# Reordering the first slab of a gated attention and pooling block: attention ahead of fold and pooling, smaller weight loads, three doubled buffers

**Trace summary.** The page is one execution under the profiler, slowest core; times in us unless marked ns, Lnnn a source line. Parts: engine busy times, 40 slices in busy tenths (PEclk is TensorE's granted clock), DMA queues, the critical chain, the costliest instruction groups (busy, mean ns, idle before and its releaser), DMA issues.

```text
span 481.2 us, 7247 instructions; the slowest of 8 cores (476.5 to 481.2 us)
## 1 busy us (share of the span) xinstructions
PE 408.3 (85%) x2296; PEld 199.0 (41%) x2296; DVE 242.8 (50%) x349; ACT 186.4 (39%) x303; POOL 161.7 (34%) x213
## 2 busy tenths in 40 slices
PE   0177588974999999897999998997999988999893
PEld 0143454432444444443444444443444443444341
DVE  1343556674366663456575744475454545623235
ACT  4134454532447332453475424434243323321111
POOL 3345344423135612235225423233414251222301
PEclk9998699987899999998999999998999999999987
DMA  7999999992004000112603001116000001340004
GB/s 224 234 219 165 158 232 237 159 166 49 0 1 167 9 2 0 46 71 95 228 3 130 1 2 41 49 45 250 13 2 1 0 1 44 138 170 0 1 0 175
DMA packets 15909, 42.45 MB, mean 88 GB/s; under 512 B 1408, under 2 KB 2048, under 8 KB 15872
## 3 DMA queue, kind: packets, MB, share of 16 engines
q0 software_dynamic: 6800, 13.24, 17.8%
q1 hardware_dynamic: 9072, 28.75, 17.2%
HBM read 46.84 MB, written 8.39 MB: 115 GB/s over the span
## 4 chain that ended last, share of the span: by engine, by line
PE 66%; DVE 10%; issue 9%; ACT 6%; DMA 4%; POOL 4%; DVEq 1%; ACTq 0%; POOLq 0%; SPq 0%
PE ps L570 37%; PE ps L698 8%; PE ps L684 5%; PE ps L673 5%; PE ps L582 4%; DMA sb_w_kv<-w_in_l 3%; PE ps L633 2%; DVE sb_xb L958 2%; ACT sb_ts L750 2%; DVE sb_sz L937 2%; DVE sb_qg L857 1%; ACT sb_ts L749 1%; PE ps L649 1%; PE ps L595 1%; POOL sb_st_rs L472 1%
## 5 line engine op out<-in xcount | busy, mean ns | idle before, releaser
L570 PE MATMUL ps<-sb_hT,sb_w_g 128*128 128x512 bf16 x512 | 118.6, 380 | 0.0
L543 POOL TENSOR_TENSOR sb_mT<-sb_sg 128x512 bf16<-128x512 f32 x32 | 42.3, 1323 | 141.0 <-DVE sb_sg L951 141.0
L570 PEld LDWEIGHTS ps<-sb_hT,sb_w_g 128*128 128x128 bf16 x512 | 49.7, 98 | 58.6 <-issue 2.1
L698 PE MATMUL ps<-sb_w_out,sb_mT 128*128 128x512 bf16 x256 | 60.4, 387 | 6.8 <-POOL sb_mT L543 4.1
L787 ACT ACTIVATE sb_sg<-ps 128x512 f32<-128x512 f32 x32 | 19.1, 596 | 74.9 <-POOL sb_mT L543 65.3
L947 DVE SCALAR_TENSOR_TENSOR sb_sg<-sb_sg,ps 128x512 f32<-128x512 f32 x32 | 21.9, 683 | 49.2 <-PE ps L673 49.2
L921 DVE TENSOR_TENSOR sb_PT<-sb_PT,sb_msk 128x1024 bf16<-128x1024 bf16 x32 | 26.6, 832 | 29.9 <-ACT sb_PT L773 29.7
L698 PEld LDWEIGHTS ps<-sb_w_out,sb_mT 128*128 128x128 bf16 x256 | 24.8, 99 | 35.8 <-issue 9.8
L570 PE MATMUL ps<-sb_hT,sb_w_pz 128*128 128x512 bf16 x128 | 34.3, 417 | 5.6 <-DVE sb_qg L857 5.4
L800 ACT ACTIVATE sb_sg<-sb_xb 128x1024 bf16<-128x1024 f32 x16 | 16.9, 1057 | 54.6 <-DVE sb_xb L958 54.6
L469 POOL TENSOR_SCALAR sb_st_rs<-sb_st_ss 128x1 f32<-128x1 f32 x33 | 6.8, 206 | 92.7 <-ACT sb_sg L800 63.7
(11 more groups left out here) (83 smaller groups left out, 554.1 us busy)
## 6 DMA issues: line engine op xcount, KB each, us to landing
sb_xb<-x_c SPq DMA_DIRECT2D x32, 512.0 KB, 6.7
out_c<-sb_xb SPq DMA_DIRECT2D x16, 512.0 KB, 2.9
sb_w_g<-w_in_l POOLq DMA_DIRECT2D x8, 512.0 KB, 37.4
sb_w_out<-w_out_l POOLq DMA_DIRECT2D x1, 2048.0 KB, 45.2
sb_cs<-cosT SPq DMA_DIRECT2D x4, 256.0 KB, 6.3
sb_sn<-sinT SPq DMA_DIRECT2D x4, 256.0 KB, 7.7
sb_w_q<-w_in_l POOLq DMA_DIRECT2D x1, 1024.0 KB, 21.9
sb_w_out<-w_puT_l POOLq DMA_DIRECT2D x1, 1024.0 KB, 24.8
```

The lines of the kernel that those rows point to most:

```text
L543: e.tensor_tensor(out=mT[:, st[2], :], in0=sg0[:, :], in1=sg1[:, :], op=ALU.add).then_inc(sem("pool_m"), 1)
L570: mm = e.matmul(bank(bankof[st], n), lhsT=wt[:, kc, :], rhs=hT[s % 2][:, kc, 0:n], start=(kc == 0), stop=(kc == 7))
L698: mm = e.matmul(bank(y + half), lhsT=mT[:, kc, t * 128:(t + 1) * 128], rhs=w_out[:, kc, half * 512:(half + 1) * 512], start=(kc == 0), sto ...
```

**Timings so far.**

| | before |
|---|---|
| median of 3 runs (lowest to highest) | 481.69 us (480.45 to 481.76) |
| the profiled execution's own time | 482.77 us |
| its span, slowest core (all cores) | 481.2 us (476.5 to 481.2) |
| TensorE matmul busy | 408.3 us, 85% |
| VectorE / ScalarE / GpSimd busy | 50% / 39% / 34% |
| mean granted TensorE clock, slowest core | 0.955 |

**Computes.**

```python
h = rms_norm(x, norm_gain)                     # x: (2, 8192, 1024) float32
pool_u, pool_z, q, k, v, attn_z, gate_logits = split(h @ w_in)
pooled = trailing_means(pool_u, (2, 4, 8, 16)) - pool_u          # 4 groups of 128 channels
pooled = einsum('bsgc,gcd->bsgd', pooled, pool_w) * pool_scale
pool_branch = (pooled * silu(pool_z)) @ w_branch_pool
o = sliding_window_gqa_with_sinks(rope(q), rope(k), v, sinks)    # window 128, 8 query heads, 2 kv heads
attn_branch = (o * silu(attn_z)) @ w_branch_attn
g = sigmoid(gate_logits)
x = x + (g[0] * pool_branch + g[1] * attn_branch) @ w_out
return rms_norm(x, final_gain)
```

**Patch.** Slab 0 and the loads are put in another order:

- Identity and constants are loaded from ScalarE's queue, and a small Exp runs there before the constants land.
- Weight loads become steps of their own (LW), not tied to a tile's statistic. Key/value weights are first. Query, attention gate and branch weights are loaded in halves with a semaphore each; the query weights have a new layout.
- All transposes of slab 0 stand one tile behind their copies, ahead of the value chunks. The halo's transposed tile has a place of its own (in mT) and no longer shares slab 1's.
- Slab 1's rows are loaded after half of the attention gate weights have landed.
- After the queries of slab 0 comes its attention (att), interleaved with the transposes and values of slab 1 (slab1); then slab 1's key, the fold, the halo's history; then slab 0's pooling, interleaved with slab 1's queries and the first two merge gate chunks (pool, qk, gates).
- pu, sz and spz have two buffers each. The scratch that descriptors of GpSimd's queue get is set to 8192.

```diff
+    pl.add("LT", 0)
     pl.add("LX", HALO, 0)
-    pl.add("LT", 0)
+    pl.add("LW", "kv")
+    head = (0, 0), (0, 1), (0, 2), (0, 3), (HALO, 0)
+    loads = {0: ("q0",), 1: (), 2: ("q1",), 3: ("z0", "z1"), 4: ("puT", "pz")}
+    for n, tile in enumerate(head):
+        pl.add("SQ", *tile)
+        pl.add("CP", *tile)
+        for name in loads[n]:
+            pl.add("LW", name)
+        if n > 0:
+            chunk("TR", *head[n - 1])
+    for t in range(NT):
+        pl.add("LX", 1, t)
     for t in range(2):
-        pl.add("SQ", 0, t)
-        pl.add("CP", 0, t)
-    for t in range(NT):
-        chunk("TR", 0, t)
-        nxt = (0, t + 2) if t < 2 else ((HALO, 0) if t == 2 else None)
-        if nxt is not None:
-            pl.add("SQ", *nxt)
-            pl.add("CP", *nxt)
-        if t > 0:
-            chunk("V", 0, t - 1)
-    g1 = a1(1)
+        chunk("V", 0, t)
     pl.one("QK", 0, 4)
+    for t in range(2, NT):
+        chunk("V", 0, t)
     chunk("TR", HALO, 0)
-    chunk("V", 0, 3)
-    next(g1)
+    pl.one("QK", 0, 0)
+    qa(0, 4)
     pl.one("QK", HALO, 4)
-    qa(0, 4)
+    qa(0, 0)
     chunk("V", HALO, 0)
-    pl.one("QK", 0, 0)
+    pl.one("QK", 0, 1)
     qa(HALO, 4)
-    for c in range(1, 4):
+    for c in range(2, 4):
         pl.one("QK", 0, c)
         qa(0, c - 1)
+    qa(0, 3)
+    pl.add("LT", 1)
...
+    drive([att(0), slab1()])
+    pl.one("QK", 1, 4)
+    chunk("V", 1, 3)
     for kc in range(8):
         chunk("FA" if kc % 2 == 0 else "FB", 0, kc)
         if kc == 3:
-            qa(0, 3)
+            qa(1, 4)
+    for oc in (4, 5):
+        pl.add("LW", "g", oc)
+    pl.add("LW", "b1")
+    for oc in (6, 7):
+        pl.add("LW", "g", oc)
+    pl.add("LW", "out")
     for g in range(4):
         chunk("HP", HALO, g)
-    next(g1)
-    chunk("PU", 0, 0)
-    next(g1)
-    pl.add("PF", 0, 0)
-    drive([b(0), chain(g1, a2(1))])
...
+    drive([pool(0), qk(1), gates()])
     chunk("PU", 1, 0)
     pl.add("PF", 1, 0)
```

```diff
+    def att(s):
+        pl.give(pl.two("S", s, 0, 0))
+        pl.give(pl.two("S", s, 0, 1))
+        chunk("Z", s, 0)
+        yield
+        for t in range(NT):
+            pv = pl.two("PV", s, t, 0)
+            if t < 3:
+                pl.give(pl.two("S", s, t + 1, 0))
+            yield
+            pl.add("PV1", s, t)
+            pl.add("FD", s, t)
+            pl.give(pv)
+            if t < 3:
+                pl.give(pl.two("S", s, t + 1, 1))
+                chunk("Z", s, t + 1)
+            yield
+            if t > 0:
+                chunk("FT", s, t - 1)
+            yield
+        chunk("FT", s, 3)
+        yield
+    def pool(s):
+        chunk("PU", s, 0)
+        yield
+        for g in range(4):
+            if g < 3:
+                chunk("PU", s, g + 1)
+            yield
+            pl.add("PF", s, g)
+            pz(s, g)
+            yield
+    def slab1():
+        yield
+        for t in range(NT):
+            pl.add("SQ", 1, t)
+            pl.add("CP", 1, t)
+            pl.add("LW", "g", t)
+            if t == 1:
+                pl.add("LW", "b0")
+            if t > 1:
+                chunk("V", 1, t - 2)
+            yield
+            if t > 0:
+                chunk("TR", 1, t - 1)
+            yield
+            yield
+        chunk("V", 1, 2)
+        yield
+        chunk("TR", 1, 3)
+        yield
...
+                        if st == ("LX", 1, 0):
+                            e.wait_ge(sem("w_z0"), 16)
...
-                        if nth[st] > 1:
-                            e.wait_ge(sem("dve_go"), nth[st] - 1)
-                        e.activation(out=sz[:, :], in_=bank(bankof[st]), func=AF.Tanh, scale=0.5).then_inc(sem("act_sz"), 1)
+                        if nth[st] > 2:
+                            e.wait_ge(sem("dve_go"), nth[st] - 2)
+                        e.activation(out=sz[nth[st] % 2][:, :], in_=bank(bankof[st]), func=AF.Tanh, scale=0.5).then_inc(sem("act_sz"), 1)
```

More of the change, by code:

```diff
@@ L253, in make_plan, with qk, gates @@
         if kc == 3:
-            qa(0, 3)
+            qa(1, 4)
[5 more added lines that the diff above has]
+    pl.add("LW", "out")
     for g in range(4):
         chunk("HP", HALO, g)
-    next(g1)
-    chunk("PU", 0, 0)
-    next(g1)
-    pl.add("PF", 0, 0)
-    drive([b(0), chain(g1, a2(1))])
+    def qk(s):
+        for c in range(4):
+            pl.one("QK", s, c)
+            if c > 0:
+                qa(s, c - 1)
+            yield
+        qa(s, 3)
+        yield
+    m0 = m(0)
+    def gates():
+        for _ in range(6):
+            yield
+        next(m0)
+        yield
+        next(m0)
+        yield
+    drive([pool(0), qk(1), gates()])
     chunk("PU", 1, 0)
@@ L266, in make_plan @@
             ga = a1(s + 2)
-            drive([b(s + 1), m(s)], ga)
+            drive([b(s + 1), m0 if s == 0 else m(s)], ga)
             drive([chain(ga, a2(s + 2)), o(s)])
@@ L276, in build_program @@
 def build_program():
-    nc = bass.Bass("TRN2", target_bir_lowering=False)
+    nc = bass.Bass("TRN2", target_bir_lowering=False, dynamic_dma_scratch_size=8192)
     def din(name, shape):
@@ L314, in build_program @@
         w_pu = sb("w_pu", [128, 8, 512], BF16)
-        w_q = sb("w_q", [128, 8, 512], BF16)
+        w_q = sb("w_q", [128, 4, 8, 128], BF16)
         w_z = sb("w_z", [128, 8, 512], BF16)
@@ L338, in build_program @@
         vA = sb("vA", [128, 9, 2, 65], BF16)
-        sz = sb("sz", [128, 512], F32)
+        sz = [sb(f"sz{i}", [128, 512], F32) for i in range(2)]
         PT = [sb(f"PT{i}", [128, 2, 4, 128], BF16) for i in range(2)]
@@ L342, in build_program @@
         qg = [sb(f"qg{i}", [128, 4, W], BF16) for i in range(2)]
-        pu = sb("pu", [128, 16 + W], F32)
+        pu = [sb(f"pu{i}", [128, 16 + W], F32) for i in range(2)]
         pA = sb("pA", [128, 16 + W], F32)
@@ L348, in build_program @@
         pooled = sb("pooled", [128, W], F32)
-        spz = sb("spz", [128, W], F32)
+        spz = [sb(f"spz{i}", [128, W], F32) for i in range(2)]
         gpT = [sb(f"gpT{i}", [128, 4, W], BF16) for i in range(2)]
@@ L353, in build_program @@
         mT = sb("mT", [128, 8, W], BF16)
+        hTh = mT[:, 4:6, :].rearrange("p a b -> p (a b)").rearrange("p (k t) -> p k t", k=8)
         mstage = gpT[1][:, 0:2, :].rearrange("p a b -> p (a b)").bitcast(F32)[:, 0:384]
@@ L381, in build_program, with h_of @@
             xprev[st] = xorder[n - NX] if n >= NX else None
+        cp_no, cps = {}, {True: 0, False: 0}
+        for st in pl.steps:
+            if st[0] == "CP":
+                cps[st[1] <= 0] += 1
+                cp_no[st] = cps[st[1] <= 0]
+        def h_of(s):
+            return hTh if s == HALO else hT[s % 2]
         def tile_no(s, t):
@@ L389, in xs_wait @@
         def xs_wait(e, s, t):
[L390 to L393, removed]
+            e.wait_ge(sem("dve_xs" if s <= 0 else "act_xs"), cp_no[("CP", s, t)])
         def kslot(s, t):
@@ L482, in _ @@
                         rstd(stat[st], "act_ss", nth[st])
[L483 to L487, removed]
+                    elif k == "LW":
+                        if s == "kv":
+                            wload(w_kv.rearrange("p a b -> p (a b)"), w_in_d[:, IN_KV:IN_KV + 2048], "kv")
+                        elif s in ("q0", "q1"):
+                            c = 2 * int(s[1])
+                            wload(w_q[:, c:c + 2, :, :].rearrange("p a b c -> p (a b c)"),
+                                  w_in_d[:, IN_Q + 1024 * c:IN_Q + 1024 * (c + 2)], s)
+                        elif s in ("z0", "z1"):
+                            c = 4 * int(s[1])
+                            wload(w_z[:, c:c + 4, :].rearrange("p a b -> p (a b)"),
+                                  w_in_d[:, IN_Z + 512 * c:IN_Z + 512 * (c + 4)], s)
+                        elif s == "puT":
@@ L488, in _ @@
                             wload(pw, pw_d[:, :, :], "pw")
                             wload(puT, puT_d[:, :, :], "puT")
[L490 to L502, removed]
+                        elif s == "pz":
+                            wload(w_pz.rearrange("p a b -> p (a b)"), w_in_d[:, IN_PZ:IN_PZ + 4096], "pz")
+                        elif s in ("b0", "b1"):
+                            c = 4 * int(s[1])
+                            wload(w_bp[:, c:c + 4, :, :].rearrange("p a b c -> p (a b c)"),
+                                  w_bp_d[:, c:c + 4, :, :].rearrange("p a b c -> p (a b c)"), "bp%d" % (c // 4))
+                            wload(w_ba[:, c:c + 4, :, :].rearrange("p a b c -> p (a b c)"),
+                                  w_ba_d[:, c:c + 4, :, :].rearrange("p a b c -> p (a b c)"), "ba%d" % (c // 4))
+                        elif s == "g":
+                            oc = st[2]
+                            wload(w_g[:, oc, :, :, :].rearrange("p a b c -> p (a b c)"),
+                                  w_in_d[:, IN_G + 2048 * oc:IN_G + 2048 * (oc + 1)], f"g{oc}")
+                        elif s == "out":
+                            e.wait_ge(sem("pe_fa"), 4)
```

(72 more changed lines are left out.)

5 lines of the change are left out of this document (removed).

**Effect.** New time over old: 1.0247, so slower.

| | before | after |
|---|---|---|
| median (lowest to highest) | 481.73 us (480.45 to 481.89), 4 runs | 493.25 us (492.45 to 494.33), 4 runs |
| ratio after / before | | 1.0247, 95% interval 1.0217 to 1.0276 |
| the profiled execution's own time | 482.77 us | 492.45 us |
| its span, slowest core (all cores) | 481.2 us (476.5 to 481.2) | 490.9 us (487.1 to 490.9) |
| start of slab 1's first pooling chunk | 118.5 us | 131.4 us |

The account below looks back on a forecast made before the run. The bound was taken to be the head before slab 1's pooling at 118.5 us, with TensorE idle 46.8 us. Sum: 481.7 - 20.5 (earlier pooling) - 3.5 (gate chunks) + 3 (clock) = about 461 us, range 453 to 473.

Parts of the forecast that it names:

- Weights at 17 us: In the head, key/value weights, now requested first, should land near 17 us instead of 22.8; their wait was 9.6 us.
- End of slab 0's queries at 38 us: In the head, slab 0's queries should end at 38 us, where it was 53.7.
- all transposes precede their users: In the head's new order all transposes come before the steps using them, one ground for the queries ending at 38 us.
- Attention 26 us, key and fold 7 us, pooling 27 us: After the queries: four 6.5 us attention steps to 64, key/value/fold chunks 7 us to 71, 14 chunks, pooling chain to 98.
- 3 us for the clock: In the head, bunched waits may lower the granted clock again (0.87 in the old stretch), costing some 3 us.
- Two gate chunks ahead, 3.5 us: Two gate chunks are already done when slab 1's pooling starts, a gain of 3.5 us.
- Doubled buffers, nothing added: The doubled buffers act mostly in the same stretch, the head; nothing was added for them.
- The way named as the strongest to a slower kernel: Slab 1's rows land 15 us late, GpSimd paces pooling: head 122 us, time 485 us; chance of slower 0.04.

**Why the prediction was wrong.**

The forecast was 461 us against 481.7, a gain of 20; measured were 493.25 us, a loss of 11.5. The bound was named rightly: all of the difference lies ahead of slab 1's first pooling chunk, which moved from 118.5 to 131.4 us.

**The main cause.** The kernel became slower for two separate reasons.

- The halo's 128 rows of input were requested behind the rotary tables and the mask, at 5.8 us, and landed at 26.1 us. Their scaling stands in VectorE's order ahead of the last transposed tile of slab 0, so the key chunk of slab 0 waited 10.3 us (7.4 to 12.0 on the eight cores) and started at 30.9 us. Requesting the halo's rows ahead of the tables, and nothing else, brought the key chunk to 22.2 us and the kernel from 493.25 to 484.07 us: 9.2 us, the larger part.
- Attention of slab 0 on its own, with the pooling behind it, takes longer than the two interleaved. The interleaved middle put back gave 4.9 us alone (488.37 us) and 5.2 us on top of the earlier halo (478.88 us). The split middle alone, put into the kernel before with the doubled buffers, cost 6.6 us (487.92 against 481.33 us). On the slowest core of each of these two runs the head, without the two gate chunks, was 6.0 us longer, with TensorE 3.2 us more idle and 2.8 us longer busy with the same matmuls.

With both undone the rest of the change makes the kernel 0.5% faster than before (ratio 0.995, 0.9932 to 0.9968).

**Weights at 17 us: right.** The key/value weights, requested first, landed at 18.6 us instead of 22.6, and the wait for them fell from 9.6 to 2.2 us.

**End of slab 0's queries at 38 us: the step that failed.** The forecast took the largest wait away and did not ask what stands next in the order of each engine. The first scores, which need these queries, started at 53.1 us, where the queries were done at 53.7 before. The sentence that all transposes precede their users holds for TensorE's list, but the users wait for VectorE's copy of the last tile, and one list orders all engines. The halo's step, moved ahead of that copy, made the key chunk wait for the halo's rows. Even with the rows early, the first scores started at 44.4 us: 6 us of the estimate were too bold, as the rotary steps pace the query chunks (TensorE waited 5.1 us for the last of them before the first scores).

**Attention 26 us, key and fold 7 us, pooling 27 us: 60 us forecast, 78.3 measured.** The first two of these terms failed too.

- Attention was 36.4 us. A step took 6.95 us, near the 6.5 of the forecast, but the fourth step does not end the attention: its last transposes ended at 85.5 us, 32.4 us after the first scores, and the last values and transposes of slab 1 followed to 89.5. From 80.0 us on TensorE was busy 4.8 of 9.5 us. With the scaled copies of slab 1 one turn later in ScalarE's order, so that an exponential no longer stood behind a wait of 1.6 us, the stage shrank by 5.3 us and the kernel by 4.1 (489.19 us).
- Key, values, fold and the halo's history were 13.1 us. Key, values and fold took 8.2 of it. The history, which the forecast did not list, took 4.9: a wait of 1.8 us for VectorE's copy of the last folded weights, then 32 matmuls.
- Pooling with slab 1's queries and two gate chunks was 28.8 us. This term was right: there TensorE is fed with chunks (24.5 of 28.8 us busy).

**3 us for the clock: too few.** The granted clock, at each moment 1.2 or 2.4 GHz, was on average 0.73 of full speed in the attention stage and 0.64 in the fold stretch. Over the whole head TensorE was busy 80.5 us instead of 71.6; 3.5 of that are the gate chunks, which leaves 5.4 us more for the same matmuls. How much of it reached the kernel's end is not shown. The clock hardly set the length of the attention stage: in the same execution core 5 had 0.89 in it and needed 35.4 us, core 0 had 0.73 and needed 36.4. The Trainium skill, TensorE: Matmul & The Clock Gate, Part 1, says that the clock has two settings, half and full, chosen by how busy the array has lately been. The trace agrees in part. Behind the wait of 5.3 us for the last query the clock was 0.51 from 53.1 to 58.0 us, and it was 1.00 throughout the fed pooling stretch. But the busy share of a whole stretch does not order the clocks: key and fold, 82% busy, had 0.64, and attention, 68% busy, 0.73.

**Two gate chunks ahead, 3.5 us: right.** The part behind slab 1's pooling start is 3.2 us shorter. **Doubled buffers, nothing added: right.** Put alone into the kernel before they gave 481.33 against 481.28 us.

**The way named as the strongest to a slower kernel** had the right sign for the wrong reason. It had slab 1's rows land late. They did not hold up the attention stage: ScalarE went from an exponential straight to the square sum of the first of them at 59.9 us. It was the halo's rows that came late.

**What to carry to other kernels.**

When one list sets the order of all engines, a step moved forward is moved forward on every engine that takes part in it. For each step that waits for a transfer, read what stands behind it on VectorE and ScalarE, not only on TensorE. A stage that is a chain of dependent steps, such as attention, needs independent matmuls between its links; here taking pooling and queries out of it made a full stretch and a thin one, and the thin one cost some 6 us more than the full one saved. A gain on the first wait of a chain is to be counted only up to the next wait in line: here 10.3 us of VectorE behind 9.6 us of weights, and in the kernel with both parts undone 10.0 us for the fold's weights.

**What the runs showed of the hardware.**

- A transfer requested 2.3 us later landed 11.3 us later. The halo's 512 KB, issued at 3.48 us ahead of the rotary tables, landed at 14.8; issued at 5.80 us behind them, at 26.1, while the key/value, query and attention gate weights (issued from 5.67 to 16.2 us by GpSimd) went through the same 16 DMA engines. The DMA share from 8.0 to 26.1 us was 1.05. The Trainium skill, DMA: Bandwidth & Descriptors, Queues, rings and completion order, says that each DMA engine takes turns between the queues that have work, and takes the descriptors of one queue in order. The two landings agree with that; the turns themselves no run here shows.
- Cores that ran the same program showed different clocks, and the length of this stage hardly followed them. In one execution of the changed kernel the granted clock of the attention stage lay between 0.73 and 0.89 on the eight cores. Core 5, at 0.89, had TensorE busy 21.8 us in a stage of 35.4; core 0, at 0.73, 24.8 us in one of 36.4. With the later scaled copies the clock was 0.83 to 0.89 and the stage 30.5 to 31.1 us on all eight, so a shorter chain came with a higher clock; which of the two follows from which, these runs do not show.
- A scratch of 8192 for the descriptors of GpSimd's queue instead of the default, together with the doubled buffers, changed nothing measurable (481.33 against 481.28 us).
